# Routing logits token-major inside the output projection, root and shift applied per token, block bookkeeping behind the first one-hot

## The diff under test

- The scaled input (x times gain and modulation factor, without the inverse root and without the shift) is made by ScalarE per channel chunk inside the output projection, in its own buffer. TensorE multiplies it by the routing weights with the tokens on the output's partitions, two chunks behind the projection.
- The sum of squares comes out with a token per partition (a column per tile of 128 tokens), and the root is taken on those columns. Logits are multiplied by the inverse root per token, and a bias is added that holds shift times routing weights, from matmuls ahead of the projection.
- The token rows are turned from the scaled input; VectorE multiplies them by the inverse root and adds the shift from a row-major copy. GpSimd's queue makes that copy: it stores the shift to DRAM from its column form and loads it on all partitions.
- Places in the first 32 blocks come from the counts in two operations; one-hots follow. The bases of further blocks and the rest of the bookkeeping stand behind the one-hots, in VectorE's program and TensorE's.
- Matmuls that count the tokens ahead are merged over tiles. The wait of the expert loads on the end of the routing is gone; one stands ahead of the further blocks.

```diff
                     sp.dma_start(small[:, :], small_in[1]).then_inc(s_small[1].sem, 16)
-                sp.wait_ge(*since(ro_done[l], 1))
-
                 with sp.Fori(1, E // 2) as j:
...
                 last.then_inc(ml_hT[l].sem, 1)
 
-            def route(l):
+            def route_bias_sums(l):
+
+                wr = par("w_route", KC, GROUPS + E)
+                for w in range(l, 2):
+                    for k in range(KC):
+                        last = mm(bank[2][:, (GROUPS + E) * w:(GROUPS + E) * (w + 1)],
+                                  modT[:, l, 3 * KC + k, w:w + 1].to_broadcast([P, P]), wr[:, k, :], start=k == 0, stop=k == KC - 1)
+                last.then_inc(ro_br[l].sem, 1)
+
+            def logits(l, k):
 
                 wr = par("w_route", KC, GROUPS + E)
                 nr = GROUPS + E
+                pe.wait_ge(*since(n2_u[l], k + 1))
+                n = len(TILES[l])
+                for i, t in enumerate(TILES[l]):
+                    last = mm(bank[0][:, nr * i:nr * i + nr], scaled[:, k, P * t:P * t + P], wr[:, k, :],
+                              start=(k, i) == (0, 0), stop=(k, i) == (KC - 1, n - 1))
+                if k == KC - 1:
+                    last.then_inc(ro_mm[l].sem, 1)
+
+            def token_sums(l):
+
+                pe.wait_ge(*since(n2_ac[l], KC - 1))
+                for i in range(len(TILES[l])):
+                    last = mm(bank[3][:, i:i + 1], nbuf2[:, 1536 + P * i:1536 + P * (i + 1)], ones[:, 0:1])
+                last.then_inc(n2_mm[l].sem, 1)
+
+            def h2_turn(l, i):
+
+                t = TILES[l][i]
+                if i >= 2:
+                    pe.wait_ge(*since(h2_row[l], i - 1))
                 for k in range(KC):
-                    pe.wait_ge(*since(h2_ready[l], k + 1))
-                    last = mm(bank[0][0:nr, 0:NT[l]], wr[:, k, :], hT[:, k, T0[l]:T], start=k == 0, stop=k == KC - 1)
-                last.then_inc(ro_cm[l].sem, 1)
-                pe.wait_ge(*since(ro_cc[l], 1))
-                for i in range(len(TILES[l])):
-                    last = tr(bank[1][:, nr * i:nr * i + nr], lgT[:, P * i:P * i + P])
-                last.then_inc(ro_mm[l].sem, 1)
-
-            def h2_rows(l):
-
-                for i, t in enumerate(TILES[l]):
-                    if i >= 2:
-                        pe.wait_ge(*since(h2_row[l], i - 1))
-                    for k in range(KC):
-                        last = tr(psum[:, 512 * (4 + 2 * (i % 2)) + P * k:512 * (4 + 2 * (i % 2)) + P * (k + 1)],
-                                  hT[:, k, P * t:P * t + P])
-                    last.then_inc(h2_T[l].sem, 1)
+                    last = tr(psum[:, 512 * (4 + 2 * (i % 2)) + P * k:512 * (4 + 2 * (i % 2)) + P * (k + 1)],
+                              scaled[:, k, P * t:P * t + P])
+                last.then_inc(h2_T[l].sem, 1)
 
             def positions(l):
 
                 n = len(TILES[l])
                 m = ro["m"][l]
+
+                def flat(a, b):
+                    return m[:, a:b, :].rearrange("p n e -> p (n e)")
                 pe.wait_ge(*since(ro_m[l], 1))
-                for i in range(n):
-                    for k in range(i):
-                        mm(bank[1][:, E * i:E * i + E], ones, m[:, k, :], start=k == 0, stop=False)
-                    mm(bank[1][:, E * i:E * i + E], const("tri_x"), m[:, i, :], start=i == 0, stop=True)
+                mm(bank[1][:, 0:E * n], const("tri_x"), flat(0, n), start=True, stop=n == 1)
+                for i in range(1, n):
+                    mm(bank[1][:, E * i:E * n], ones, flat(0, n - i), start=False, stop=i == n - 1)
                 for i in range(n):
                     last = mm(bank[1][0:E, 256:257], m[:, i, :], ones[:, 0:1], start=i == 0, stop=i == n - 1)
...
                 n = len(TILES[l])
                 for i, t in enumerate(TILES[l]):
+                    if ready:
+                        pe.wait_ge(*since(ready, i + 1))
                     for half in range(2):
                         last = mm(bank[5][64 * half:64 * half + 64, :], onehot[s][:, i, :],
                                   hT[:, 4 * half:4 * half + 4, P * t:P * t + P], start=i == 0, stop=i == n - 1)
@@ -959,6 +981,7 @@
                 pe.wait_ge(*since(h2_row[l], len(TILES[l])))
                 pe.wait_ge(*since(mo_oh[l], 1))
                 moe_rows(l, 0, mo_xs[l])
+                block_bases(l)
                 pe.wait_ge(*since(mo_xk[l], 1))
                 moe_x(mo_xT[l])
 
...
+                route_bias_sums(l)
                 pe.wait_ge(*since(br_done[l], BRG + 2))
                 for c in range(KC):
                     n = base_br[l] + BRG + c // 2
@@ -1125,10 +1149,16 @@
                         last = mm(bank[4 + c % 4][:, 0:NT[l]], w[:, k, P * (c % 2):P * (c % 2) + P], hT[:, k, t0:T],
                                   start=k == 0, stop=k == KC - 1)
                     last.then_inc(wo_mm[l].sem, 1)
-                norm(nbuf2[:, 1536:1536 + NT[l]], NT[l], bank[3], n2_ac[l], n2_mm[l])
-                route(l)
-                h2_rows(l)
+                    if c >= 2:
+                        logits(l, c - 2)
+                for k in range(KC - 2, KC):
+                    logits(l, k)
+                token_sums(l)
+                for i in range(2):
+                    h2_turn(l, i)
                 positions(l)
+                for i in range(2, len(TILES[l])):
+                    h2_turn(l, i)
                 moe(l)
                 combine(l)
 
...
                 root(trs[:, 0:P * (n - 1)])
                 root(trs[:, P * (n - 1):P * n])
+
+            def scale_and_squares(l):
+
+                n = NT[l]
+                for c in range(KC):
+                    act.wait_ge(*since(res1[l], c + 1))
+                    for w in range(l, 2):
+                        last = fn(scaled[:, c, 256 * w:256 * w + 256], xT[:, c, 256 * w:256 * w + 256], ACT.Copy, scale=normA[:, c, w:w + 1])
+                    done(last, n2_u[l].sem)
+                    if c < KC - 1:
+                        if c >= 2:
+                            act.wait_ge(*since(n2_ac[l], max(c - 2, 1)))
+                        done(fn(cut(nbuf2, 512 * (c % 2), n), xT[:, c, T0[l]:T], ACT.Square, scale=D ** -0.5), n2_sq[l].sem)
+                root(rst[:, 0:len(TILES[l])])
 
             def modulate(t0, t1, scaled, ready, shift, factor):
...
                 act.wait_ge(*since(br_done[l], BRG + 2))
-                squares(nbuf2, 2, T0[l], T, n2_ac[l], n2_sq[l], res1[l])
-                modulate(T0[l], T, n2_nt[l], h2_ready[l], modT[:, l, 3 * KC:4 * KC, :], normA)
-                act.wait_ge(*since(ro_cm[l], 1))
-                done(fn(lgT[:, 0:NT[l]], bank[0][0:GROUPS + E, 0:NT[l]], ACT.Copy), ro_cc[l].sem)
-
-                for i, t in enumerate(TILES[l]):
-                    act.wait_ge(*since(h2_T[l], i + 1))
-                    b = 4 + 2 * (i % 2)
-                    done(fn(hT[:, :, P * t:P * t + P], cut(psum, 512 * b, KC, P), ACT.Copy), h2_row[l].sem)
+                scale_and_squares(l)
                 act.wait_ge(*since(ro_ei[l], 1))
                 done(fn(ro["ge"][l], ro["ge"][l], ACT.Exp), ro_ex[l].sem)
                 act.wait_ge(*since(ro_ei[l], 2))
...
+                nr = GROUPS + E
                 lg, le, oh12, m = (ro[k][l] for k in ("lg", "le", "oh", "m"))
                 oh1, oh2 = oh12[:, 0, :, :], oh12[:, 1, :, :]
                 iota = const("iota")
-                logits = cut(bank[1], 0, n, GROUPS + E)
                 dve.wait_ge(*since(ro_mm[l], 1))
-                free(V.tensor_tensor(lg, logits[:, :, 0:GROUPS], bc(br[:, 0:GROUPS].unsqueeze(1), P, n, GROUPS), ALU.add))
-                done(V.tensor_tensor(le, logits[:, :, GROUPS:], bc(br[:, GROUPS:].unsqueeze(1), P, n, E), ALU.add), ro_in[l].sem)
-                dve.wait_ge(*since(ro_in[l], 1))
+                logits = cut(bank[0], 0, n, nr)
+                free(V.tensor_tensor(lg, logits[:, :, 0:GROUPS], bc(rst[:, 0:n].unsqueeze(2), P, n, GROUPS), ALU.mult))
+                link(V.tensor_tensor(le, logits[:, :, GROUPS:], bc(rst[:, 0:n].unsqueeze(2), P, n, E), ALU.mult))
+                for o, a, b in ((lg, 0, GROUPS), (le, GROUPS, nr)):
+                    v = o.rearrange("p (w t) e -> p w t e", t=2)
+                    last = V.tensor_tensor(v, v, bc(route_bias[:, l:2, a:b].unsqueeze(2), P, 2 - l, 2, b - a), ALU.add)
+                    if a == 0:
+                        free(last)
+                done(last, ro_in[l].sem)
+                chain()
 
...
 
+            def h2_rows(l, i):
+
+                t = TILES[l][i]
+                b = 4 + 2 * (i % 2)
+                dve.wait_ge(*since(h2_T[l], i + 1))
+                dve.wait_ge(*since(sh_ld[l], 16))
+                done(V.scalar_tensor_tensor(hT[:, :, P * t:P * t + P], cut(psum, 512 * b, KC, P), rst[:, i:i + 1],
+                                            cut(mix, 2048 + D * (t // 2), KC, P), ALU.mult, ALU.add), h2_row[l].sem)
+
```

(99 more changed lines are left out.)

## The computation

```python
def rmsnorm(x, g):
    xf = x.astype(jnp.float32)
    y = xf * lax.rsqrt(jnp.mean(xf * xf, axis=-1, keepdims=True) + EPS)
    return y.astype(x.dtype) * g

def modulate(h, shift, scale):
    return h * (1 + scale) + shift

def hier_route(h, w_rg, b_rg, w_re, b_re):
    f32 = jnp.float32
    hf = h.astype(f32)
    p_group = jax.nn.softmax(hf @ w_rg.astype(f32) + b_rg.astype(f32), axis=-1)
    g_star = jnp.argmax(p_group, axis=-1)
    logit_e = (hf @ w_re.astype(f32) + b_re.astype(f32)).reshape(-1, N_GROUPS, EXP_PER_GROUP)
    logit_sel = jnp.take_along_axis(logit_e, g_star[:, None, None], axis=1)[:, 0]
    top_v, top_i = lax.top_k(logit_sel, TOP_K)
    ...
```

## Baseline

| what | value |
|---|---|
| median of 3 runs | 2290.71 us (2289.47 to 2291.18) |
| the profiled execution: time, span | 2293.92 us, 2292.2 us |
| TensorE busy | 2027.3 us (88%) |
| VectorE busy | 727.2 us (32%) |
| ScalarE busy | 470.2 us (21%) |
| GpSimd busy | 44.0 us (2%) |
| moved by DMA, mean rate | 565.96 MB, 247 GB/s |
| rate in the slices in which the experts run | 428 to 430 GB/s |

### Its profile

The page is one execution under the profiler, slowest core; times in us unless marked ns, Lnnn a source line. Parts: engine busy times, 40 slices in busy tenths (PEclk is TensorE's granted clock), DMA queues, the critical chain, the costliest instruction groups (busy, mean ns, idle before and its releaser), DMA issues. The chain is left out here.

```text
span 2292.2 us, 23220 instructions
## 1 busy us (share of the span) xinstructions
PE 2027.3 (88%) x8666; PEld 1044.7 (46%) x8666; DVE 727.2 (32%) x1672; ACT 470.2 (21%) x907; POOL 44.0 (2%) x64
## 2 busy tenths in 40 slices
PE   5999989889998899999998599989877998888884
PEld 2556444556443333333333358777765333333332
DVE  2894223355423311111111595223634111011102
ACT  4011133322002211111111401242202111111111
POOL 1010000000000000000000110000000000000000
PEclk9999999999998899999999799999988999999997
DMA  9682111100342499999996464321063899999994
GB/s 393 253 285 82 55 55 55 37 19 28 128 184 102 181 429 429 428 429 429 428 429 280 174 257 160 116 92 37 28 251 124 343 429 429 428 426 430 428 427 154
DMA packets 64896, 565.96 MB, mean 247 GB/s; under 512 B 7616, under 2 KB 7616, under 8 KB 30912
## 3 DMA queue, kind: packets, MB, share of 16 engines
q1 hardware_dynamic: 51216, 510.86, 54.5%
q0 software_dynamic: 13616, 54.27, 6.5%
HBM read 543.34 MB, written 21.76 MB: 247 GB/s over the span
## 5 line engine op out<-in xcount | busy, mean ns | idle before, releaser
L646 PE MATMUL psum<-hT,ring 128*128 128x512 f32 (+1 forms) x1664 | 584.9, 510 | 17.0 <-ACT hT L1143 9.0
L646 PEld LDWEIGHTS psum<-hT,ring 128*128 128x128 f32 x1664 | 318.3, 194 | 260.5 <-issue 231.8
L646 PE MATMUL psum<-slotA,mix 128*64 128x512 f32 x1536 | 345.6, 599 | 21.0 <-DMA slotA<-w_up_dram 19.4
L646 PE MATMUL psum<-slotB,mix 128*64 128x512 f32 x1536 | 342.7, 595 | 20.0 <-DMA slotB<-w_up_dram 19.0
L1143 ACT ACTIVATE mix<-psum 128x512 f32<-128x512 f32 (+2 forms) x290 | 149.4, 537 | 972.7 <-PE psum L646 934.9
L646 PEld LDWEIGHTS psum<-slotA,mix 128*64 128x64 f32 x1536 | 113.1, 138 | 226.6 <-issue 226.6
L646 PEld LDWEIGHTS psum<-slotB,mix 128*64 128x64 f32 x1536 | 112.4, 137 | 224.3 <-issue 224.3
L1833 DVE TENSOR_TENSOR mix<-mix,psum 64x512 f32<-64x512 f32 x64 | 44.3, 691 | 489.7 <-ACT mix L1143 489.7
L1855 DVE CUSTOM_DVE_ANT_0 slotB<-slotB,slotA 128x1024 f32<-128x1024 f32 x160 | 183.7, 1219 | 26.2 <-ACT slotA L1143 26.1
L646 PE MATMUL psum<-hT,mix 128*64 128x512 f32 x768 | 181.1, 605 | 9.3 <-DVE mix L1829 9.3
L1957 DVE COPY mix<-psum 128x512 f32<-128x512 f32 x64 | 44.3, 692 | 377.6 <-PE psum L646 377.6
(11 more groups left out here) (191 smaller groups left out, 1046.6 us busy)
## 6 DMA issues: line engine op xcount, KB each, us to landing
slotA<-w_gate_dram SPq DMA_DIRECT2D x32, 2048.0 KB, 10.3
slotA<-w_up_dram SPq DMA_DIRECT2D x32, 2048.0 KB, 14.8
slotA<-w_down_dram SPq DMA_DIRECT2D x32, 2048.0 KB, 11.7
slotB<-w_gate_dram SPq DMA_DIRECT2D x32, 2048.0 KB, 10.3
slotB<-w_up_dram SPq DMA_DIRECT2D x32, 2048.0 KB, 14.8
slotB<-w_down_dram SPq DMA_DIRECT2D x32, 2048.0 KB, 11.7
ring<-win_dram SPq DMA_DIRECT2D x52, 1024.0 KB, 4.9
slotB<-wmod_t_dram POOLq DMA_DIRECT2D x40, 1024.0 KB, 7.8
```

What stands on the lines that cost most here:

```text
L646: return nc.tensor.matmul(o, a, b, start=start, stop=stop)
```

## Measured

New time over old: 0.9947, so faster.

The changed kernel takes 2280.24 us (median of 5, 2275.32 to 2281.0) against 2290.71 us for the kernel before on the same chip: the ratio is 0.9947, with a 95% interval of 0.9933 to 0.9962. The medians lie 10.5 us apart; the ratio by itself stands for some 12 us. The profiled execution took 2280.24 us and its span is 2278.5 us, 13.7 us less than the span before.

A forecast was written before the change was run, and what follows sets the result against it. It took a serial chain from output projection to first expert as the bound, with the weight stream setting the pace after. Gains of 12 us (layer 0) and 10 (layer 1) less 3 give 19 us: 2272 us, range 2263 to 2282.

The forecast's parts named there:

- the frame: Output projection to first expert: a serial chain, then the weight stream sets the pace; time removed moves the end one for one.
- the price of the shift's copy: Shift stored in 4-byte elements beside branch weights: part of 3 us taken off, with bases' matmuls and slow first matmuls.
- a slow clock at the first expert: Slow first matmuls behind TensorE's idle stretch, 0.46 us each in layer 1's first gather; part of 3 us taken off.
- way to the other side: Logit products cost far more inside the projection, shift copy holds up layer 1's branch weights: near 2297 us; slower, chance 0.04.
- routing products: 24 small logit products inside the output projection, lengthening it by 8 us in layer 0 and 4 us in layer 1.
- the norm: Layer 0, behind the projection: only last residual, square, sums and tiny root remain, about 5 us; routing starts 9 us earlier.
- The bookkeeping from the counts to the first gather: Layer 0: counts' start to one-hot shrinks from 11 to about 4 us; two tiles turned late give 4 us back.
- the sum for layer 1: Layer 1: 4 us more projection, 16 us of chain instead of 27, no turning behind the counts; about 10 us gained.

## Looking back

### Why the prediction was right, and which step was mis-sized

The forecast was 2272 us with a range of 2263 to 2282 us; the kernel took 2280.24 us, so the direction and the range held, near the upper end. It saw the frame rightly and mis-sized several terms. That the time fell inside the range is in part luck: behind the start of the projection 13 us more were gained than forecast, in the branches 15 us more were lost, and the two misses nearly cancelled.

**The frame held.** The forecast said that a serial chain runs from the output projection to the first expert, that the weight stream sets the pace from there, and that time taken out of the chain moves the end one for one. The load of expert 2 in layer 1 is asked for 16.4 us earlier than before (1769.55 against 1785.95 us), and the last expert starts 15.6 us earlier (2227.99 against 2243.56 us): the experts between hand the gain on and lose less than 1 us of it. Of the 16.4 us the end of the span got 13.7.

**The step that failed: the price of the shift's copy.** The forecast took off 3 us for three things together: the element-wise store of the shift beside the branch weights, the matmuls for the bases of further blocks, and a slow clock at the first expert. The store alone costs some 16 us: with it left out (and other numbers loaded as the shift row) the kernel took 2264.1 us. This is the main cause why 10.5 us were gained and not 26. The branch stages became 9.3 and 8.4 us longer, in layers 0 and 1; in layer 0 the branch weights asked for behind the store were used 12.3 us after that in place of 4.3 us. The same stores alone, put into the kernel before, made it 22 us slower (2311.66 against 2289.62 us), and the changed kernel with the same bytes stored in pieces of 64 in place of 4 bytes had the time back (2260.61 us). The forecast did name this collision in layer 1 as part of its way to the other side; it left out layer 0. There the loads do have time in hand later in the stage (a step takes 10.3 us, a load some 4.3 us), but near its start TensorE waits for the very next load: 0.87 us before the change, 8.88 us with the stores.

The Trainium skill bears on this twice, in "DMA: Bandwidth & Descriptors". Its section "Rules for kernel authors" says that an access whose last dimension isn't contiguous is lowered to one descriptor per element, and advises to rearrange it. The runs agree with that as far as a duration can: 4 KB as 1024 elements landed in 9.5 us, as 64 runs of 64 bytes in 1.7 us (medians); the number of descriptors doesn't show in the trace. Its section "Issuing engines are not separate DMA queues" says that transfers started by different engines run on the same 16 DMA engines and interleave; the trace agrees, since with GpSimd's stores ahead of it a load issued by SyncE landed in 12.2 us in place of 4.1.

**The projection cost less than estimated.** The forecast allowed 8 us in layer 0 and 4 us in layer 1 for the routing products (scaled input times routing weights) inside the projection. They cost 2.8 and 2.1 us. In layer 0 a chunk with its products takes 7.76 in place of 6.87 us, so 0.9 us for a group of eight passes where 0.15 us a pass would give 1.2, and only five groups stand ahead of the last residual. Beyond that, the bias matmuls ahead of the projection fill an idle time of 3.6 us: the stretch to the first residual took 7.25 us at a granted clock of 1.00, where it had taken 8.87 us at 0.81.

**The chain behind the projection: the norm was sized rightly, the rest too small.** For layer 0 the forecast cut the stretch from the last residual to the first use of the logits by 17 us, from 22 to 5; it fell by 17.2 us. The bookkeeping from the counts to the first gather was to bring 7 us less 4 for the tiles turned late; it brought 4.3. The gather of the first expert brought about 2.8 us more: its 16 matmuls took 3.65 us at a clock of 1.00, where they had taken 6.51 us at 0.55. The forecast had put the clock at the first expert down as a loss. TensorE now turns the last two tiles just ahead of this gather, but how much that gives varies: with the element-wise stores left out, the same 16 matmuls took 5.20 us at 0.70. In layer 1, where nothing is turned there, the gather took 3.68 us for 8 matmuls in both kernels. From the projection's start to the load of expert 2, 21.6 us were gained where 12 were forecast.

**A slip in the sum for layer 1.** The forecast's own terms, 4 us more projection and 16 us of chain instead of 27, give 7 us; it took 10. With 7 it would have come to 2275 us. Measured were 2.1 us more projection, 12.9 us of chain instead of 27.1, and 1.2 us less from the gather to the load of expert 2, together 13.3 us.

So the sum, gains behind the projection's start less losses, was 35 - 18 and not 22 - 3. Of the 17 us that this leaves two pieces of 1.7 us went to the last expert's down matmuls.

### What to carry to other kernels

Before a small transfer is put beside a stream of large ones, look at its access pattern rather than its size: 16 KB in single elements cost some 16 us here, and the same bytes in runs of 64 bytes cost nothing that could be measured. Ask of each such transfer which load is asked for next behind it and when an engine wants it; moved behind the loads that had no time in hand, the same stores cost 12 us less (2268.3 against 2280.2 us). And a wait on TensorE can cost more than it lasts: here 8.0 us of longer waiting came with 3.0 us more in the step behind it, at a mean granted clock of 0.78 in place of 1.00.

### What the runs showed of the hardware

- A store of 1024 single elements of 4 bytes from SBUF to DRAM took 9.2 to 10.1 us to land beside branch weights, and 11.3 to 14.9 us beside projection and expert weights; 64 pieces of 64 bytes took 1.6 to 1.7 us. A load of 768 KB asked for behind two such stores landed in 12.2 us with single elements and in 4.2 us with pieces of 64 bytes. The page doesn't show the difference in its packets: the changed kernel has 65313 packets with single elements and with pieces of 64 bytes alike, 7776 of them under 512 B. Only the time to landing and the waits behind it tell.
- The granted clock behind a wait: after 8.88 us of idle time on TensorE the next 13.56 us ran at a mean of 0.78, where the step with 0.87 us of idle time ahead of it ran at 1.00 (10.60 us). That turned 8.0 us of longer waiting into 11.0 us.
- The last expert's 16 down matmuls took 3.65 us in both layers of the kernel before and 5.35 us in both of the changed kernel, with the same idle time of 0.52 us ahead of them. The windows over the last expert's gate and up matmuls and over what follows them, in layer 1 of the kernel after; the columns are time, busy time and count of PE, PEld, DVE, ACT and POOL, TensorE's granted clock, DMA share and GB/s:

```profile
2227.99:2235.73 7.74, 7.08 (x32) 2.60 (x32) 0.00 (x0) 0.59 (x1) 0.00 (x0) 1.00 0.48 195
2235.73:2243.60 7.87, 5.78 (x20) 2.10 (x20) 1.38 (x2) 0.38 (x1) 0.00 (x0) 0.78 0.01 2
```

  The same of the kernel before:

```profile
2243.56:2251.30 7.74, 7.08 (x32) 2.61 (x32) 0.00 (x0) 0.59 (x1) 0.00 (x0) 1.00 0.53 216
2251.30:2257.50 6.20, 4.08 (x20) 1.58 (x20) 1.38 (x2) 0.38 (x1) 0.00 (x0) 1.00 0.01 3
```

  The clock fell from 1.00 to a mean of 0.78; before it stayed at 1.00. With the stores left out the 16 matmuls took 5.35 us in layer 0 and 3.65 us in layer 1, and the kernel before with nothing but the stores added took 5.28 and 3.65 us, so it isn't a property of the change's code; what decides it was not tested.
